# Tokens kept in their own order in a projection, attention and output kernel, instead of a permuted order

### What is the reference?

```python
# per core: x (4096, 1024) f32; 8 heads of mixer A, 8 of mixer B, head size 64
hdn  = rmsnorm(x, norm_gain)
q_a, k_a, v_a, g_a, q_b, k_b, v_b, g_b = split(hdn @ w_in)         # w_in (1024, 3328)
q, k = rope(rmsnorm(q)), rope(rmsnorm(k))                          # both mixers
o_a  = banded_attention(q_a, k_a, v_a, 127, sinks) * silu(g_a)     # 2 key/value heads
# mixer B: (window, dilation) in (128, 1), (512, 4), (2048, 16): query t reads keys t - j*dilation,
# j = 0..128; the three outputs are merged by their softmax denominators
o_b  = dilated_attention(q_b, k_b, v_b) * silu(g_b)
out  = x + concat(o_a, o_b) @ w_out
```

### Which lines change?

The permutation goes away. Blocks of x are read and written as plain rows, with one DMA of 128 rows where there were four of 32. Queries and keys are stored alike from `o16`; the copies `kp16` and their semaphores go. In the attention the queries of dilation 4 and 16 become strided moving operands (every 4th or 16th element; before, runs of 128 or of 32 elements), and their outputs are written to every 4th float of the PSUM row (before, to runs of 128 or 32). Dilation 1 now reads and writes contiguous runs (before, 16 runs of 8). The copy of a residue group into `acc` writes every 4th float (before, runs of 128). Cosine, sine and mask tables are built for the plain order; their sizes stay. The diff, without the tables, declarations and repeated lines:

```diff
 def wait_o16_free(e, k):
     if k >= NSO:
-        if is_q(k - NSO):
-            e.wait_ge(d_o16[k % NSO], 16 * qs_of_slot(k - NSO))
-        else:
-            e.wait_ge(s_kp, ks_upto(k - NSO))
+        e.wait_ge(d_o16[k % NSO], 16 * (k // NSO))
 def load_x_tile(e, k):
-    xv = T["x"].rearrange("(n j a r) d -> n r a j d", j=NJJ, a=NA, r=NR)
-    for a in range(NA):
-        e.dma_start(out=xt[k % NXT][32 * a:32 * a + 32, :], in_=xv[k // 4][k % 4][a]).then_inc(d_xt[k % NXT], 16)
+    e.dma_start(out=xt[k % NXT][:], in_=T["x"][128 * k:128 * k + 128, :]).then_inc(d_xt[k % NXT], 16)
...
-        def to_token_order(k):
-            x = ks_upto(k) - 1
-            e.wait_ge(s_o16, k + 1)
-            if x >= NKP:
-                e.wait_ge(d_kp[x % NKP], 16 * (x // NKP))
-            e.tensor_copy(out=kp16[x % NKP][:].rearrange("p (j a r) -> p r a j", a=NA, r=NR),
-                          in_=o16[k % NSO][:].rearrange("p (r a j) -> p r a j", a=NA, r=NR)).then_inc(s_kp, 1)
...
         for k in range(NTB * NQK):
             add(k)
-            i = k % NQK
-            for x in range(k - 4, k + 1) if i == NQK - 1 else (k - 4,):
-                if i >= 4 and not is_q(x):
-                    to_token_order(x)
...
-        vbv = T["VBs"].rearrange("(n j a r) m e -> n r a j m e", j=NJJ, a=NA, r=NR)
+        vbv = T["VBs"].rearrange("(n r i) m e -> n r i m e", r=NR, i=128)
...
-            def qk(t0, queries, col, width):
+            def qk(t0, q0, col, width):
...
-                                 rhs=queries(Qc[sl][p, :]), start=True, stop=True)
+                                 rhs=Qc[sl][p, q0:q0 + (width - 1) * J.dil + 1:J.dil], start=True, stop=True)
...
-                    return qk(TB * J.n + 128 * kb, lambda t: tokens(t)[:, nq, :, 8 * qb:8 * (qb + m)], col, 128 * m)
+                    return qk(TB * J.n + 128 * kb, TB * nq + 128 * qb, col, 128 * m)
-                    return qk(TB * n + r, lambda t: quarter(t)[:, nq, r, :], col, 128)
+                    return qk(TB * n + r, TB * nq + r, col, 128)
-                    return qk(W * w + 4 * a + J.r, lambda t: tokens(t)[:, :, 4 * J.r + a, :], col, 128)
+                    return qk(W * w + 4 * a + J.r, 4 * a + J.r, col, 128)
...
-                              lambda t: t.rearrange("p (q j) -> p q j", j=NJJ)[:, :, 8 * qb:8 * (qb + m)])
+                    return pv(tile, col, 128 * m, lambda t: t[:, 128 * qb:128 * (qb + m)])
-                    return pv(tile, col, 128, lambda t: t[:, 128 * r:128 * r + 128])
+                    return pv(tile, col, 128, lambda t: t[:, r:512:NR])
-                              lambda t: t.rearrange("p (n a j) -> p n a j", a=NA, j=NJJ)[:, :, a, :])
+                    return pv(tile, col, 128, lambda t: t[:, a:512:NA])
...
-            dst = acc[:].rearrange("p t (n r i) -> p t n r i", r=NR, i=128)[:, :, :, G.r, :]
-            src = ol_ps[g % 2][:].rearrange("p t (n i) -> p t n i", i=128)
-            e.tensor_copy(out=dst, in_=src).then_inc(s_read, 1)
+            e.tensor_copy(out=acc[:, :, G.r:W:NR], in_=ol_ps[g % 2][:]).then_inc(s_read, 1)
...
-            for a in range(NA):
-                e.dma_start(out=ov[k // 4][k % 4][a], in_=o3[k % 4][32 * a:32 * a + 32, :]).then_inc(d_o3[k % 4], 16)
+            e.dma_start(out=T["out"][128 * k:128 * k + 128, :], in_=o3[k % 4]).then_inc(d_o3[k % 4], 16)
```

More of the change, by code:

```diff
@@ L21 @@
 NTB = S // TB
-NR, NA, NJJ = 4, 4, 32
+NR, NA = 4, 4
 C_QA, C_KA, C_VA, C_GA, C_QB, C_KB, C_VB, C_GB = 0, 512, 640, 768, 1280, 1792, 2304, 2816
@@ L134, in build_nc @@
     return nc
-NXT, NCH, NSO, NSG, NPJ, NKP = 4, 5, 6, 4, 4, 2
+NXT, NCH, NSO, NSG, NPJ = 4, 5, 6, 4, 4
 def projection_buffers(nc, c1):
@@ L159, in projection_buffers @@
         o16=[sb(f"o16_{i}", [128, TB], BF16) for i in range(NSO)],
-        kp16=[sb(f"kp16_{i}", [128, TB], BF16) for i in range(NKP)],
         g16=[sb(f"g16_{i}", [128, TB], BF16) for i in range(NSG)],
@@ L170, in project @@
     cosb, sinb, sq16, qc16, rinv, ta, tb, tc = (B[n] for n in ("cosb", "sinb", "sq16", "qc16", "rinv", "ta", "tb", "tc"))
-    o16, kp16, g16, vst, vast = (B[n] for n in ("o16", "kp16", "g16", "vst", "vast"))
+    o16, g16, vst, vast = (B[n] for n in ("o16", "g16", "vst", "vast"))
     tr_ps, pj_ps, ms_ps, rot_ps = (B[n] for n in ("tr_ps", "pj_ps", "ms_ps", "rot_ps"))
@@ L177, in project @@
     d_const = sem("d_const")
-    d_o16, d_kp, d_g16, d_vst = sems("d_o16", NSO), sems("d_kp", NKP), sems("d_g16", NSG), sems("d_vst", 2)
+    d_o16, d_g16, d_vst = sems("d_o16", NSO), sems("d_g16", NSG), sems("d_vst", 2)
     d_vast, d_xsT = sem("d_vast"), sems("d_xsT", 2)
@@ L183, in project @@
     s_sq, s_qc, s_lnv, s_rinv = sem("s_sq"), sem("s_qc"), sem("s_lnv"), sem("s_rinv")
-    s_ta, s_tb, s_tc, s_o16, s_kp = sem("s_ta"), sem("s_tb"), sem("s_tc"), sem("s_o16"), sem("s_kp")
+    s_ta, s_tb, s_tc, s_o16 = sem("s_ta"), sem("s_tb"), sem("s_tc"), sem("s_o16")
     s_g16, s_vb, s_va = sem("s_g16"), sem("s_vb"), sem("s_va")
@@ L190, in chain @@
         return n * NQK + i
-    is_q = lambda k: QK[k % NQK][2] == "q"
-    qs_of_slot = lambda k: sum(is_q(x) for x in range(k % NSO, k + 1, NSO))
-    ks_upto = lambda k: sum(not is_q(x) for x in range(k + 1))
     def wait_o16_free(e, k):
         if k >= NSO:
-            if is_q(k - NSO):
-                e.wait_ge(d_o16[k % NSO], 16 * qs_of_slot(k - NSO))
-            else:
-                e.wait_ge(s_kp, ks_upto(k - NSO))
+            e.wait_ge(d_o16[k % NSO], 16 * (k // NSO))
     def wait_pj_free(e, g):
@@ L228, in load_x_tile @@
     def load_x_tile(e, k):
-        xv = T["x"].rearrange("(n j a r) d -> n r a j d", j=NJJ, a=NA, r=NR)
-        for a in range(NA):
-            e.dma_start(out=xt[k % NXT][32 * a:32 * a + 32, :], in_=xv[k // 4][k % 4][a]).then_inc(d_xt[k % NXT], 16)
+        e.dma_start(out=xt[k % NXT][:], in_=T["x"][128 * k:128 * k + 128, :]).then_inc(d_xt[k % NXT], 16)
     def stored(e, n):
         for s in range(NSO):
-            e.wait_ge(d_o16[s], 16 * sum(is_q(k) for k in range(s, n * NQK, NSO)))
-        for s in range(NKP):
-            e.wait_ge(d_kp[s], 16 * len(range(s, ks_upto(n * NQK - 1), NKP)))
+            e.wait_ge(d_o16[s], 16 * len(range(s, n * NQK, NSO)))
         for s in range(NSG):
@@ L304, in squares @@
         def squares(k):
-            e.wait_ge(d_xt[k % NXT], 64 * (k // NXT + 1))
+            e.wait_ge(d_xt[k % NXT], 16 * (k // NXT + 1))
             if k >= 1:
@@ L481, in add @@
             e.tensor_tensor(out=tc[cs][:], in0=ta[cs][:], in1=tb[cs][:], op=ALU.add).then_inc(s_tc, 1)
-        def to_token_order(k):
-            x = ks_upto(k) - 1
-            e.wait_ge(s_o16, k + 1)
-            if x >= NKP:
-                e.wait_ge(d_kp[x % NKP], 16 * (x // NKP))
-            e.tensor_copy(out=kp16[x % NKP][:].rearrange("p (j a r) -> p r a j", a=NA, r=NR),
-                          in_=o16[k % NSO][:].rearrange("p (r a j) -> p r a j", a=NA, r=NR)).then_inc(s_kp, 1)
         for b, c in enumerate(WCOLS):
             if b == 1:
-                e.wait_ge(d_xt[1], 64)
+                e.wait_ge(d_xt[1], 16)
             e.dma_start(out=w16[:, :, c:c + 256], in_=w_view[:, :, c:c + 256]).then_inc(d_w[b], 16)
@@ L497, in gpsimd @@
             add(k)
-            i = k % NQK
-            for x in range(k - 4, k + 1) if i == NQK - 1 else (k - 4,):
-                if i >= 4 and not is_q(x):
-                    to_token_order(x)
     def sync(e, load_first_pair):
-        vbv = T["VBs"].rearrange("(n j a r) m e -> n r a j m e", j=NJJ, a=NA, r=NR)
-        vav = T["VAs"].rearrange("(n j a r) e -> n a j r e", j=NJJ, a=NA, r=NR)
+        vbv = T["VBs"].rearrange("(n r i) m e -> n r i m e", r=NR, i=128)
+        vav = T["VAs"].rearrange("(n r i) e -> n i r e", r=NR, i=128)
         def load_x(k):
@@ L520, in store_qk @@
             k = chain(n, i)
[L521 to L528, removed]
+            dst = T["QTs" if QK[i][2] == "q" else "KTs"][QK[i][3]]
+            e.wait_ge(s_o16, k + 1)
+            e.dma_start(out=dst[:, n * TB:(n + 1) * TB], in_=o16[k % NSO][:]).then_inc(d_o16[k % NSO], 16)
         def store_vb(n, j):
@@ L696, in scores @@
                 e.wait_ge(s_exp, k - 1)
-            tokens = lambda t: t.rearrange("p (n q j) -> p n q j", q=16, j=NJJ)
-            quarter = lambda t: t.rearrange("p (n r i) -> p n r i", r=NR, i=128)
-            def qk(t0, queries, col, width):
+            def qk(t0, q0, col, width):
                 for h in range(2):
@@ L777, in run @@
                     tile = heads(V1[sl][:, 4 * (J.n - 4 * J.w) + kb + 1, :])
-                    return pv(tile, col, 128 * m,
-                              lambda t: t.rearrange("p (q j) -> p q j", j=NJJ)[:, :, 8 * qb:8 * (qb + m)])
+                    return pv(tile, col, 128 * m, lambda t: t[:, 128 * qb:128 * (qb + m)])
                 b0 = 2 * J.half
@@ L798, in res16 @@
                     tile = heads(V16[sl][:, 4 * a + J.r, w, :])
-                    return pv(tile, col, 128,
```

(31 more changed lines are left out.)

### What does the profiler show before the change?

One profiled execution on the slowest core, in us unless ns is written; L12 is line 12 of the kernel. 1 busy time (PEld: TensorE's weight loads), 2 busy tenths in 40 slices (PEclk: granted clock), 3 DMA queues, 4 the chain that ended last, 5 costly groups with the idle time before them and its releaser, 6 DMA issues.

```text
span 987.7 us, 23444 instructions; the slowest of 8 cores (961.0 to 987.7 us)
## 1 busy us (share of the span) xinstructions
PE 803.3 (81%) x7405; PEld 433.6 (44%) x7456; DVE 646.2 (65%) x782; ACT 632.3 (64%) x950; POOL 360.2 (36%) x266
## 2 busy tenths in 40 slices
PE   1976798999999999999975677776667877797997
PEld 1432343443433444344443455554455655542443
DVE  2662394876949587694936478887667887832333
ACT  3762676677677667766769777888997988700000
POOL 3551164473635547373724442233441111200000
PEclk9987899999999999999989687888898989998999
DMA  9999575382634537147168896543777658079997
GB/s 178 164 203 163 119 129 138 90 176 61 159 112 118 152 92 170 44 91 178 56 182 218 176 230 164 134 132 89 194 197 190 168 148 203 3 216 303 301 308 235
DMA packets 188583, 157.64 MB, mean 160 GB/s; under 512 B 121008, under 2 KB 165040, under 8 KB 187952
## 3 DMA queue, kind: packets, MB, share of 16 engines
q1 hardware_dynamic: 156224, 116.24, 49.7%
q0 software_dynamic: 16208, 13.11, 8.4%
q10 hardware_dynamic: 16032, 26.78, 8.2%
HBM read 109.42 MB, written 48.23 MB: 160 GB/s over the span
## 4 chain that ended last, share of the span: by engine, by line
PE 41%; issue 15%; ACT 14%; DMA 14%; DVE 10%; POOL 3%; ACTq 1%; SPq 1%; DVEq 1%; POOLq 0%
PE pj_ps L252 18%; ACT Pb L830 6%; PE st_ps L1050 5%; PE ol_ps L1050 5%; DMA w<-w_in 4%; DMA MTs<-Mx 4%; PE ol_ps L765 4%; PE pj_ps L272 3%; DMA GTs<-g 3%; DVE tot L886 2%; PE st_ps L704 2%; PE rot_ps L264 2%; DVE tb L419 2%; ACT junk L308 2%; DVE Pb L866 2%
## 5 line engine op out<-in xcount | busy, mean ns | idle before, releaser
L252 PE MATMUL pj_ps<-xsT,w 128*128 128x512 bf16 x1314 | 312.4, 390 | 14.1 <-DVE vst L434 8.6
L830 ACT ACTIVATE Pb<-st_ps 128x1024 bf16<-128x1024 f32 (+1 forms) x236 | 226.4, 1012 | 38.8 <-PE st_ps L704 37.6
L481 POOL TENSOR_TENSOR tc<-ta,tb 128x512 f32<-128x512 f32 x104 | 136.7, 1317 | 215.2 <-DVE tb L419 215.2
L765 PE MATMUL ol_ps<-Pb,V 128*64 128x128 bf16 (+1 forms) x1616 | 155.0, 253 | 66.8 <-DVE M L896 38.0
L252 PEld LDWEIGHTS pj_ps<-xsT,w 128*128 128x128 bf16 x1344 | 130.9, 100 | 175.5 <-issue 32.5
L411 DVE SCALAR_TENSOR_TENSOR ta<-pj_ps,gv,cosb 128x512 f32<-128x512 f32 x104 | 77.0, 741 | 116.5 <-ACT qc L329 116.2
L765 PE MATMUL ol_ps<-Pb,ones_sb 128*64 128x128 bf16 (+1 forms) x1616 | 151.8, 249 | 0.0
L765 PEld LDWEIGHTS ol_ps<-Pb,V 128*64 128x64 bf16 x1616 | 97.9, 120 | 108.5 <-issue 103.0
L866 DVE TENSOR_TENSOR Pb<-Pb,mask_b 128x1024 bf16<-128x1024 bf16 (+1 forms) x172 | 115.8, 693 | 40.3 <-ACT Pb L830 39.7
L426 DVE TENSOR_TENSOR o<-tc,rinv 128x512 bf16<-128x512 f32 x104 | 132.8, 1289 | 5.7 <-DMA QTs<-o 5.7
L704 PE MATMUL st_ps<-Qc,Kc 64*128 64x128 bf16 (+1 forms) x1616 | 108.4, 252 | 34.5 <-ACT Pb L830 30.1
(11 more groups left out here) (51 smaller groups left out, 884.0 us busy)
## 6 DMA issues: line engine op xcount, KB each, us to landing
x<-x SPq DMA_DIRECT2D x128, 128.0 KB, 4.8
out<-acc ACTq DMA_DIRECT2D x128, 128.0 KB, 4.3
xt<-x SPq DMA_DIRECT2D x120, 128.0 KB, 4.0
QTs<-o SPq DMA_DIRECT2D x64, 128.0 KB, 3.9
GTs<-g ACTq DMA_DIRECT2D x64, 128.0 KB, 3.7
Qc<-QTs SPq DMA_DIRECT2D x16, 512.0 KB, 7.4
Gc<-GTs SPq DMA_DIRECT2D x16, 512.0 KB, 5.8
w<-w_in POOLq DMA_DIRECT2D x13, 512.0 KB, 27.1
```

The lines of the kernel that those rows point to most:

```text
L252: i = e.matmul(pj(g)[:], lhsT=w16[:, dc, col:col + 128], rhs=xsT[n % 2][:, dc, :], start=(dc == 0), stop=(dc == 7))
L481: e.tensor_tensor(out=tc[cs][:], in0=ta[cs][:], in1=tb[cs][:], op=ALU.add).then_inc(s_tc, 1)
L765: i = e.matmul(at(ol[p, t, :]), lhsT=ones_sb[:] if t else v[h], rhs=pb[:, h, col:col + width], start=begin, stop=J.last and col + width == ...
L830: e.activation(out=Pb[k % NP][:, :, J.col0:], in_=st_ps[k % 2][:, :, J.col0:], func=AF.Exp).then_inc(s_exp, 1)
```

### How long did it take before?

| | us |
|---|---|
| median of 3 runs (lowest to highest) | 988.41 (985.59 to 997.58) |
| profiled execution, its own time | 989.29 |
| span of its slowest core (others from 961.0) | 987.7 |
| busy: TensorE / VectorE / ScalarE / GpSimd | 803.3 / 646.2 / 632.3 / 360.2 |
| mean granted TensorE clock of that core, as a share of 2.4 GHz | 0.928 |

### What did the forecast say?

The prediction took VectorE and GpSimd, slowing each other, to limit the projection, and saw strided PSUM writes loading TensorE in the attention. Its terms were 988 - 3 - 2 - 2 + 15, or 996 us, range 968 to 1,032.

### Did it help?

Slower: a run takes 1.5% more time than it did.

The changed kernel takes 1005.44 us (median) where the kernel before takes 988.9 us beside it: a ratio of 1.0153, 95% interval 1.0102 to 1.0204. It is slower, by about 16 us. Some medians in this document include a run that was disturbed by a slow die; the ratios leave such runs out.

What follows compares the result with a forecast made beforehand.

Steps and rivals of the forecast that it cites:

- the right side: Whole kernel: 996 us against 988; chances: faster by over 2% 0.18, within 2% 0.5, slower by over 2% 0.32.
- Strided writes of PSUM: Attention, output matmuls: writing every 4th float may halve the rate, 0.4 us per job, 43 us of TensorE in all.
- the share on the path: Attention: of the 43 us from strided PSUM writes much is hidden; about 15 us lengthen the kernel.
- Strided reads of the queries: Attention, TensorE: queries read at every 4th or 16th element, named as new strides, with no time given.
- The strided copy into acc: Attention, VectorE: no time given to its stride; TensorE was seen waiting 0.51 us for the bank copy in dilation-16 jobs.
- The projection: Projection: product still takes about 1.4 us beside GpSimd's sum, so 0 to 5 us saved, not the copies' 113 us.
- an earlier start: Kernel start: two issues for two tiles of x instead of eight (4.26 us); first work up to 3 us sooner.
- The end: Kernel end: the last store saves about 2 us.
- The sum: Whole kernel: 988 - 3 - 2 - 2 + 15, or 996 us.

### Why the prediction had the right side, but not the right parts

**The main cause.** The change is slower, 1005.4 us against 988.9 us, because the strides in the attention cost 37.8 us there, while the projection and the output stage gave back 17.8 and 3.9 us. With the reads, the writes and the copy into `acc` all contiguous, and the rest of the change kept, the attention was back at 346.5 us (348.6 before) and the kernel took 972.55 us, 1.9% less than before (interval 1.2 to 2.6%).

**Strided writes of PSUM: rate right, cost too high.** The prediction said that a write to every 4th float halves the rate, adding 43 us of TensorE time, and put about 15 us of that on the path, as the attention's whole loss. The rate was as priced: a pair of output matmuls follows the one before by 0.11 us, not 0.055. But contiguous writes alone brought the attention back by only 5.6 us (386.4 to 380.8), and by 4.3 us once the other strides were gone. The step that failed is the share on the path, 15 us where 4 to 6 were measured. The traces show one reason: with contiguous writes and the other strides kept, TensorE often got the lower of its two clocks. In 118 of 224 steps from one dilation-16 job to the next (second half of the tokens, eight cores) it was granted 1.2 GHz, and there a step took 2.08 us, as long as with strided writes at 2.4 GHz; where the clock stayed at 2.4 GHz, a step took 1.65 us. With the reads and the copy contiguous, VectorE sets the pace instead: most groups of two jobs take 2.34 us with strided and with contiguous writes alike.

**Strided reads of the queries: not priced.** The prediction named them and gave them no time. Every 16th query makes eight score matmuls take 1.15 us instead of 0.46, every 4th 0.64 instead of 0.42. That is 48 x 0.69 = 33 us of TensorE for the 48 jobs of dilation 16 and 60 x 0.22 = 13 us for the 60 of dilation 4. Contiguous reads alone brought the attention from 386.4 to 366.8 us, 19.6 us, of which dilation 16 alone brought 15.7. It hurts there because these jobs come in a row of their own: they then follow each other by 2.07 us with no wait between them, and by 1.39 us with the reads alone contiguous. The dilation-4 jobs share groups with others in which TensorE used to wait for ScalarE (1.12 us at one group before), which fits their smaller share.

**The strided copy into acc: not priced.** VectorE's copy of a residue group writes every 4th float after the change; it took 1.22 us and takes 2.00. The description of the change names that stride, and the prediction had seen that TensorE waited 0.51 us for this very copy, but it gave the stride no time. With contiguous reads, two masks (1.28 us) and the copy filled VectorE completely in rows of two-job groups, a group every 3.03 us; with the copy contiguous as well, it was every 2.34 us and the attention fell by another 16.0 us, from 366.8 to 350.8. The three shares, 19.6, 16.0 and 4.3 us, are in the order in which the strides were taken out; in another order the hidden part would fall on others, and no run made the copy alone contiguous.

**The projection: 18 us, where 5 were forecast.** The prediction held that VectorE's product `o` would go on meeting GpSimd's sum, and that much was right: its mean from 75 to 430 us went only from 1.30 to 1.26 us. It gave 2 us to this and 3 to an earlier start, and looked at no other operation of VectorE. The scaling of x rows, `xs`, takes 1.28 us alone and up to 2.81 us when it meets a key copy of 2.87 us; its mean fell from 1.79 to 1.44 us. With four of them and thirteen products in a block, that is 4 x 0.35 + 13 x 0.04 = 1.9 us per block. The middle blocks became 1.9 us shorter on average (57.8 to 55.9), and the last block, which has no `xs`, stayed at 50 us. With the key copies put back, the mean of `xs` was 1.80 us again and the projection 11.7 us longer: the copies make about two thirds of its gain (9.5 of 15.6 us against the mean of all six runs that have the changed projection, 480.8 us). Of the other 6 us, 4.6 lie in the first block and stayed with the copies put back. The first matmul starts 2.5 us sooner, close to the 3 us forecast, and the fewer issues for x let the weight loads, which wait for the second tile of x, go out at 9.9 us instead of 17.1. That this is all of the first block's gain was not tested by itself.

**The end.** The output stage became 3.9 us shorter, where 2 were forecast; this was not taken apart.

**The sum.** The forecast of 996 us erred by only 9 us because its parts erred against each other: the attention's loss was set 23 us too low and the savings outside it about 15 us too low (21.7 against 7). The side and the nearness of the sum are thus partly luck: the one term of loss that was priced turned out small, and the loss came from two that were not.

The Trainium skill, page "SBUF — State Buffer", section "Door 1: The DMA port swizzle", says that non-contiguous PSUM patterns slow matmuls significantly. The trace agrees for every 4th float, 0.11 us against 0.055 a pair, and not for runs of 8 floats, which went at 0.05 us a pair in the kernel before; what the slower rate costs a kernel is another matter, here 4 to 6 us. The same section says that SBUF lines of 16 bytes want at least two hits each and that strides of up to 8 bf16 elements are free. The trace agrees on the direction, 0.24 us a pair for every 16th element, but not that a stride of 4 elements is free: there a pair took 0.11 us, twice the contiguous 0.055.

### What carries over to other kernels?

When an order of the data changes, list every access whose stride changes, on every engine, and price each by itself: here the reads and the copy, whose new strides were named without a price, cost 36 of 40 us, and the writes, which were priced, cost 4. Then ask of each whether its stage has room: 47 us of added TensorE time cost a tenth of that, 25 us of copying on a VectorE that had no gap once the reads were contiguous cost 16. Here the best of both would be to drop the copies of the keys but keep the queries and the copied accumulators contiguous. The run with contiguous reads and copy leaves out the work of bringing the queries into such an order, so it shows what the layout could be worth at most, 2%, not how to get it.

### What did the runs show of the hardware that was not expected?

The granted TensorE clock rose when the writes were slower. The eight cores' mean in the attention, as a share of 2.4 GHz, was 0.880 with all accesses contiguous and 0.932 with only the writes strided; it was 0.823 with contiguous writes and the other strides kept, and 0.916 with all strides. TensorE was busy in the attention for 253 us in the first of these and for 283 us in the second. The windows view of one core, contiguous and then with strided writes (us, busy us of each engine with its instructions, granted clock, DMA share, GB/s):

```profile
490.00:830.00 340.00, 243.97 (x4692) 179.08 (x4690) 258.28 (x350) 287.22 (x350) 102.12 (x100) 0.88 0.68 168
```

```profile
490.00:830.00 340.00, 270.51 (x4598) 201.18 (x4600) 253.49 (x346) 284.99 (x347) 102.34 (x100) 0.92 0.69 171
```

Contiguous pairs at the 1.2 GHz level already took 0.11 us in the kernel before (rows below: the windows view with a granted clock of 0.50, and the timeline in it), no less than strided pairs at 2.4 GHz. A strided pair at 1.2 GHz took 0.21 us (rows of the changed kernel, behind them), so that the stride halves the rate at either level.

```profile
573.80:578.00 4.20, 4.20 (x66) 3.19 (x67) 3.78 (x5) 1.92 (x2) 1.08 (x3) 0.50 0.99 337
```

```profile
575.55 0.32 PE L765 MATMUL ol_ps<-Pb,V 128*64 128x128 bf16 x2
575.66 0.32 PE L765 MATMUL ol_ps<-Pb,ones_sb 128*64 128x128 bf16 x2
```

```profile
728.00:731.50 3.50, 3.50 (x32) 2.44 (x32) 2.00 (x3) 1.75 (x3) 0.53 (x2) 0.50 0.86 170
```

```profile
728.47 0.50 PE L731 MATMUL ol_ps<-Pb,V 128*64 128x128 bf16 x2
728.69 0.50 PE L731 MATMUL ol_ps<-Pb,ones_sb 128*64 128x128 bf16 x2
```

This is one reason why half the rate cost so little: with contiguous writes more of the work fell into stretches at the lower level. Of the dilation-16 jobs whose output matmuls lie wholly at one level, 192 of 357 had 1.2 GHz with contiguous writes and the other strides kept, and 30 of 368 with all strides (eight cores). The view shows such a stretch with contiguous writes, where the jobs follow each other by 2.08 us, as they do with strided writes at 2.4 GHz. Why the clock was granted so is not shown.

```profile
752.00:769.00 17.00, 17.00 (x204) 10.85 (x202) 12.93 (x14) 10.81 (x13) 2.34 (x2) 0.50 0.54 138
```

```profile
758.54 1.15 PE L670 MATMUL st_ps<-Qc,Kc 64*128 64x128 bf16 x8
760.62 1.15 PE L670 MATMUL st_ps<-Qc,Kc 64*128 64x128 bf16 x8
```

Strided reads did not get slower with the clock. These eight score matmuls with every 16th query took 1.15 us at 1.2 GHz, as they did at 2.4 GHz in the changed kernel; with every 4th it was 0.64 us at both levels. Contiguous ones of dilation 16 took 0.46 us at 2.4 GHz and 0.65 us at 1.2 (medians of the jobs that lie wholly at one level).

Not every non-contiguous PSUM write is slow. In the kernel before, dilation 1 wrote 128 columns as runs of 8 floats and 256 columns as runs of 16. Yet a pair of 128 columns was followed by the next after 0.05 us (744.71), and a pair of 256 columns after 0.11 us (744.76), both the full rate:

```profile
744.71 0.25 PE L765 MATMUL ol_ps<-Pb,ones_sb 128*64 128x128 bf16 x2
744.76 0.30 PE L765 MATMUL ol_ps<-Pb,V 128*64 128x256 bf16 x2
744.87 0.30 PE L765 MATMUL ol_ps<-Pb,ones_sb 128*64 128x256 bf16 x2
```
